# A two-block forward pass on one core: products of zeros at the start, and two operand turns moved from TensorE to block trips through memory

### What does this kernel compute?

```python
h = h + fox_mixer(rms_norm(h, mix_norm), ...)                  # first mixer: h @ w_in, heads, @ w_out
up = rms_norm(h, ffn_norm) @ w_up                              # 2048 -> 2 * 5632
y = conv_b + sum(conv_w[t] * padded[:, t:t + seq] for t in range(3))
gate, val = split(y, 2)
h = h + (silu(gate) * val) @ w_down                            # 5632 -> 2048
u = rms_norm_2(h, norm_mix_w)
z = u @ w_in                                                   # second mixer: 2048 -> 11264
...
h = rms_norm_2(h, norm_final_w)
```

### Which lines change?

Six things are changed.

1. GpSimd clears `junk` first, and TensorE multiplies it with itself three times before it waits for its first data.
2. In the first pass, x is loaded and turned later: chunk 1 between the two halves of slot 1, chunk 2 at slot 3 (into another pair of banks), chunk 3 at slot 4. ScalarE splits the first half slot ahead of the gains' copy.
3. At the end of the first feed-forward layer, chunks 0 and 1 take block trips; TensorE turns chunk 2 at the last slot and chunk 3 in the second mixer's slot 1. The first column block there sums its slots in the order 4, 5, 0, 1, 2, 3, 6, 7.
4. The last two `downs` of that layer use other banks, with other waits.
5. In the first mixer the product with the values (`mix`) stands one slot earlier.
6. In the tail VectorE adds the last chunk's second tile ahead of `gain_tile(1)`.

```diff
         BK = [(0, 1), (2, 3), (4, 5), (6, 7)]
-        D1_BANKS, D1_TURN, D1_LAST = [BK[2], BK[3], BK[2], BK[3]], [BK[0], BK[3], BK[0], BK[3]], [BK[1], BK[0], BK[1], BK[3]]
+        D1_BANKS, D1_TURN, D1_LAST = [BK[2], BK[3], BK[2], BK[3]], [BK[0], BK[3], BK[1], BK[0]], [BK[3], BK[0], BK[1], BK[3]]
         D2_BANKS, D2_LAST = [BK[1], BK[2], BK[3], BK[1]], [BK[0], BK[2], BK[3], BK[1]]
...
         gate_sig, gated = sem("gate_sig"), sem("gated")
-        zeroed, filled = sem("zeroed"), sem("filled")
+        zeroed, filled, zeros_made = sem("zeroed"), sem("filled"), sem("zeros_made")
         lv_ready, lv_done, lv_kept = sem("lv_ready"), sem("lv_done"), sem("lv_kept")
...
-        BY_BLOCK = [TN_RES1 + m for m in range(3)] + [TN_HG + n for n in range(6)] + [TN_MERGE + n for n in range(3)] + [TN_RES2 + n for n in range(3)]
+        BY_BLOCK = [TN_RES1 + m for m in range(3)] + [TN_DOWN1 + 1, TN_DOWN1 + 3] + [TN_HG + n for n in range(6)] + [TN_MERGE + n for n in range(3)] + [TN_RES2 + n for n in range(3)]
...
                   + [4 * HG_W + k * AT_W + CW for k in range(3)] + GATE_COL[3:])
+        Z2_FIRST = [4, 5, 0, 1, 2, 3, 6, 7]
+
+        def z2_rows(c, s):
+
+            return s if c else Z2_FIRST[s]
+
         HG_AT, HG_Q = [21, 56], [15, 54]
...
             after = {"mix": 4, "turn_p": 2, "score": 0, "turn_qk": -1} if last else \
-                    {"mix": 5, "turn_p": 2, "score": 0, "turn_qk": -2}
+                    {"mix": 4, "turn_p": 2, "score": 0, "turn_qk": -2}
             return [(kind, j) for kind in ("mix", "turn_p", "score", "turn_qk") for j in range(JT)
...
         hg_x, hg_t = unit(2), unit(3)
+        down1_x, down1_t = up_x, (up_t, up_f)
         y_x, y_t = (unit(2), unit(9)), (unit(13), unit(10))
...
                             continue
-                        if first and p < NCH:
-                            load(R, p, a["w1"], s * SLOT_K * P, g * CW + k * D, wait=False)
-                            c = slice(p * CW, (p + 1) * CW)
-                            sp.dma_start(resid[:, :, c], x[:, :, c]).then_inc(x_in[p], 16)
+                        if first and p <= NCH:
+                            load(R, p, a["w1"], s * SLOT_K * P, g * CW + k * D, wait=p == NCH)
+                            if p != 2:
+                                m = max(p - 1, 1)
+                                c = slice(m * CW, (m + 1) * CW)
+                                sp.dma_start(resid[:, :, c], x[:, :, c]).then_inc(x_in[m], 16)
                             continue
...
                 for s in range(SPC):
-                    load(R4, c * SPC + s, a["w2"], s * SLOT_K * P, col)
+                    load(R4, c * SPC + s, a["w2"], z2_rows(c, s) * SLOT_K * P, col)
             for n in range(NCH):
...
         def _(pe):
-            def gemm(R, p, hi, lo, kp, banks, first, last, late=None, half=None):
+            def gemm(R, p, hi, lo, kp, banks, first, last, late=None, half=None, between=None):
...
                         m.then_inc(half, 1)
+                    if between and t == 0:
+                        between()
                 m.then_inc(slot_done, 1)
-            def turn(src, n):
+            def turn(src, n, to=turn_ps):
                     for t in range(TT):
-                        m = pe.transpose(turn_ps[:, j * T + t * P:j * T + (t + 1) * P], src(t, j), ident)
+                        m = pe.transpose(to[:, j * T + t * P:j * T + (t + 1) * P], src(t, j), ident)
                 m.then_inc(turned, 1)
...
+            pe.wait_ge(zeros_made, 1)
+            for k in range(3):
+                pe.matmul(acc[:, 2, 0:T], junk[:, 0:P], junk[:, 0:T], start=True, stop=True)
             pe.wait_ge(ident_in, 16)
...
                     pe.wait_ge(turn_dve, TN_X + 1)
-                if p in (1, 2, 3):
-                    pe.wait_ge(x_in[p], 16)
-                    turn(chunk_of_resid(p), TN_X + p)
+                if p == 3:
+                    pe.wait_ge(x_in[2], 16)
+                    turn(chunk_of_resid(2), TN_X + 1, pair3)
+                if p == 4:
+                    pe.wait_ge(x_in[3], 16)
+                    turn(chunk_of_resid(3), TN_X + 2)
                 if p in (2, 4):
                     pe.wait_ge(turn_dve, TN_X + 1 + p // 2)
-                if p == 4:
+                if p == 5:
                     turn_tabs()
...
+            def turn_second():
+                pe.wait_ge(x_in[1], 16)
+                turn(chunk_of_resid(1), TN_X + 1)
+
             def cumulate():
...
                         continue
-                    gemm(R, p, A_hi, A_lo, s, BK[c % 2], s == 0, s == SPC - 1, late, z1_half if s == SPC - 1 else None)
+                    gemm(R, p, A_hi, A_lo, s, BK[c % 2], s == 0, s == SPC - 1, late, z1_half if s == SPC - 1 else None,
+                         turn_second if first and p == 1 else None)
...
                 ups1(R, i)
-                downs(R, 2 * SPC, banks, [None, None, (down1_out, 4 * i - 3), (down1_out, 4 * i - 2)], (gated, i), steps)
+                third = None if steps else (down1_out, 4 * i - 3)
+                fourth = (down1_out, 4 * i - 3) if steps else (down1_out, 4 * i - 2)
+                downs(R, 2 * SPC, banks, [None, None, third, fourth], (gated, i), steps)
...
             def down1_steps(q):
-                if q >= 3 and q % 2 == 1:
-                    m = (q - 3) // 2
-                    pe.wait_ge(down1_out, 4 * (FFN1 - 1) + m + 1)
-                    turn(chunk_of_resid(m), TN_DOWN1 + m)
+                if q == 7:
+                    pe.wait_ge(down1_out, 4 * (FFN1 - 1) + 3)
+                    turn(chunk_of_resid(2), TN_DOWN1)
-            downs(R4 - 2, 0, D1_LAST, [None, (down1_out, 4 * (FFN1 - 1) - 1), (down1_out, 4 * (FFN1 - 1) + 1), (down1_out, 4 * (FFN1 - 1))], (gated, FFN1),
+            downs(R4 - 2, 0, D1_LAST, [(down1_out, 4 * FFN1 - 6), (down1_out, 4 * FFN1 - 4), (down1_out, 4 * FFN1 - 5), (down1_out, 4 * FFN1 - 3)], (gated, FFN1),
                   down1_steps, (B_hi, B_lo))
...
                     pe.wait_ge(down1_out, 4 * FFN1)
-                    turn(chunk_of_resid(3), TN_DOWN1 + 3)
+                    turn(chunk_of_resid(3), TN_DOWN1 + 1)
                 step = hg_step(p)
...
                     pe.wait_ge(down1_out, 4 * FFN1 - 2)
-                if p in (0, 2, 4, 6):
-                    pe.wait_ge(turn_dve, TN_DOWN1 + p // 2 + 1)
+                if p in (0, 2, 4):
+                    pe.wait_ge(turn_dve, TN_DOWN1 + (1, 2, 4)[p // 2])
                 if s == 0 and c >= 2:
                     pe.wait_ge(z2_out, c - 1)
-                gemm(R4, p, A_hi, A_lo, s, BK[c % 2], s == 0, s == SPC - 1)
+                gemm(R4, p, A_hi, A_lo, z2_rows(c, s), BK[c % 2], s == 0, s == SPC - 1)
...
-            def operand(n, hi, kt, g=None):
+            def operand(n, hi, kt, g=None, src=turn_ps):
                 if g is None:
-                    m = act.activation(hi[:, kt:kt + JT, :].rearrange("p k t -> p (k t)"), turn_ps, ACT.Copy)
+                    m = act.activation(hi[:, kt:kt + JT, :].rearrange("p k t -> p (k t)"), src, ACT.Copy)
                 else:
                     for j in range(JT):
-                        m = act.activation(hi[:, kt + j, :], turn_ps[:, j * T:(j + 1) * T], ACT.Copy,
+                        m = act.activation(hi[:, kt + j, :], src[:, j * T:(j + 1) * T], ACT.Copy,
                                            scale=gain[:, g + kt + j:g + kt + j + 1])
...
             act.dma_start(mix_rows, a["rows"][0:KT, :]).then_inc(mix_in, 16)
+            act.wait_ge(w_early, 16)
+            act.activation(w_hi[:, 0, 0:CW], raw[:, 0, 0:CW], ACT.Copy).then_inc(w0_hi, 1)
             act.wait_ge(mix_turned, 1)
...
-            act.wait_ge(w_early, 16)
-            early_split(0).then_inc(w0_hi, 1)
             act.wait_ge(early_turned, 1)
...
             def first_steps(p):
-                if p in (0, 1):
-                    operand(TN_X + 2 + p, A_hi, (2 + p) * JT, G_MIX)
-                if p == 2:
-                    act.wait_ge(filled, 3)
-                if 2 <= p <= 5:
-                    square(0, p - 2)
+                if p == 1:
+                    act.wait_ge(zeros_made, 1)
+                if p in (1, 2, 5, 6):
+                    square(0, (1, 2, 5, 6).index(p))
+                if p == 3:
+                    operand(TN_X + 2, A_hi, 2 * JT, G_MIX, pair3)
+                if p == 4:
+                    operand(TN_X + 3, A_hi, 3 * JT, G_MIX)
                 if p == 2:
                                   a["w1"][:, 3 * D:3 * D + FOX_H].rearrange("(k p) n -> p k n", p=P)).then_inc(f_in, 16)
-                if p == 4:
+                if p == 5:
                     keep_tabs()
-                if p == 6:
+                if p == 7:
                     act.wait_ge(f_in, 32)
...
                     m = (q - 3) // 2
-                    operand(TN_DOWN1 + m, A_hi, m * JT, G_MIX2)
+                    if m == 2:
```

(50 more changed lines are left out.)

### What does the profiler show before the change?

The page is one execution under the profiler, slowest core; times in us unless marked ns, Lnnn a source line. Parts: engine busy times, 40 slices in busy tenths (PEclk is TensorE's granted clock), DMA queues, the critical chain, the costliest instruction groups (busy, mean ns, idle before and its releaser), DMA issues. The chain is left out here.

```text
span 2550.6 us, 32506 instructions
## 1 busy us (share of the span) xinstructions
PE 2527.9 (99%) x11468; PEld 2100.0 (82%) x11468; DVE 1642.0 (64%) x1831; ACT 1281.3 (50%) x1617; POOL 214.3 (8%) x365
## 2 busy tenths in 40 slices
PE   8999999999999999999999999999999999999998
PEld 7888888888888888888888888888888888888886
DVE  5666665776666666776776655466566656666665
ACT  5555555655555555554344545454544444444444
POOL 0111101100000000000010100000110000000000
PEclk9999999999999999999999999999999999999999
DMA  7777777877777777767565766577776777777775
GB/s 233 258 202 220 208 213 221 240 223 226 225 224 227 222 227 221 212 182 217 177 192 174 238 189 190 173 213 246 235 223 206 230 208 220 214 223 212 215 220 156
DMA packets 270391, 545.79 MB, mean 214 GB/s; under 512 B 22011, under 2 KB 23395, under 8 KB 270179
## 3 DMA queue, kind: packets, MB, share of 16 engines
q1 hardware_dynamic: 244064, 469.82, 61.5%
q0 software_dynamic: 22192, 70.28, 9.9%
q10 hardware_dynamic: 4051, 4.59, 0.5%
HBM read 508.93 MB, written 35.68 MB: 214 GB/s over the span
## 5 line engine op out<-in xcount | busy, mean ns | idle before, releaser
L1391 DVE TENSOR_TENSOR w_lo<-raw,w_hi 128x1024 fp32r<-128x1024 f32 x887 | 1079.5, 1221 | 772.3 <-ACT w_hi L880 769.0
L880 ACT ACTIVATE w_hi<-raw 128x1024 fp32r<-128x1024 f32 x887 | 938.2, 1059 | 1039.5 <-PE acc L482 957.7
L480 PE MATMUL acc<-w_hi,A_hi 128*128 128x512 f32 x1932 | 762.1, 394 | 0.7 <-DVE w_lo L1391 0.5
L481 PE MATMUL acc<-w_lo,A_hi 128*128 128x512 f32 x1932 | 752.4, 389 | 0.0
L482 PE MATMUL acc<-w_hi,A_lo 128*128 128x512 f32 x1932 | 752.4, 389 | 0.0
L482 PEld LDWEIGHTS acc<-w_hi,A_lo 128*128 128x128 f32 x1932 | 362.8, 188 | 76.2
L480 PEld LDWEIGHTS acc<-w_hi,A_hi 128*128 128x128 f32 x1932 | 362.9, 188 | 75.2 <-DVE w_lo L1391 0.7
L481 PEld LDWEIGHTS acc<-w_lo,A_hi 128*128 128x128 f32 x1932 | 363.0, 188 | 73.4
L480 PE MATMUL acc<-w_hi,B_hi 128*128 128x512 f32 x800 | 312.6, 391 | 0.0
L480 PE MATMUL acc<-w_hi,C_hi 128*128 128x512 f32 x800 | 311.4, 389 | 0.5 <-DVE resid L1438 0.5
L482 PE MATMUL acc<-w_hi,B_lo 128*128 128x512 f32 x800 | 311.3, 389 | 0.0
(11 more groups left out here) (208 smaller groups left out, 1298.0 us busy)
## 6 DMA issues: line engine op xcount, KB each, us to landing
raw<-in_up SPq DMA_DIRECT2D x304, 512.0 KB, 4.4
raw<-in_w SPq DMA_DIRECT2D x271, 512.0 KB, 4.3
raw<-in_down SPq DMA_DIRECT2D x216, 512.0 KB, 4.6
raw<-in_wo SPq DMA_DIRECT2D x64, 512.0 KB, 5.0
turn_rows<-scratch POOLq DMA_DIRECT2D x23, 512.0 KB, 3.2
scratch<-turn_rows POOLq DMA_DIRECT2D x92, 128.0 KB, 5.8
up_rows<-scratch POOLq DMA_DIRECT2D x21, 512.0 KB, 5.2
scratch<-up_rows POOLq DMA_DIRECT2D x84, 128.0 KB, 5.1
```

Of the source, the lines that this page charges most:

```text
L480: pe.matmul(o, hi[:, kt, ts], wh, start=first and kk == 0, stop=False)
L481: pe.matmul(o, hi[:, kt, ts], wl, start=False, stop=False)
L880: act.activation(w_hi[:, q % RING, :], raw[:, q % RING, :], ACT.Copy).then_inc(w_hi_ready, 1)
L1391: dve.tensor_tensor(w_lo[:, q % RING, :], raw[:, q % RING, :], f32(w_hi[:, q % RING, :]), ALU.subtract).then_inc(w_lo_ready, 1)
```

### What were the times without the change?

| | |
|---|---|
| time, median of 3 runs | 2550.81 us |
| profiled execution: time, span | 2552.38 us, 2550.6 us |
| TensorE busy in the span | 2527.9 us (99%) |
| VectorE, ScalarE busy | 1642.0 us (64%), 1281.3 us (50%) |
| first product that TensorE makes starts | 5.83 us |
| first product of the second weight slot starts | 14.61 us |
| wait of TensorE between 1076 and 1134 us that the trace names | 0.5 us, for an addition of VectorE into `resid` |
| copy of one returned chunk into A_hi (ScalarE) | 1.05 us |
| last product starts | 2537.66 us |

### Did it help?

The kernel needs nearly the same time, 0.15% more.

| | before | after |
|---|---|---|
| time, median | 2549.63 us (17 runs) | 2554.06 us (15 runs) |
| ratio after/before | | 1.0015, 95% interval 1.0009 to 1.0022 |
| profiled execution: time, span | 2552.38, 2550.6 us | 2552.7, 2550.9 us |
| last product to the end of the span | 12.9 us | 12.1 us |

The change made the kernel slower by 0.15%, 3.8 us on 2549.63. Two more executions of the changed kernel, of 6090 and 14719 us, stand far outside its others and are left out.

What follows compares the result with a forecast made beforehand. The prediction took TensorE, busy 99% of the span, as the bound. Opening +0.5, second mixer +0.8 and tail -0.7 us made +0.6 us on 2550.8; it forecast 2551.2 us, range 2547.5 to 2554.0.

Steps and rivals of the forecast that it cites:

- Opening, forecast +0.5 us: First pass over x: later loads and turns move the third slot's start; overlap later gives little back; +0.5 us.
- two cases: Third slot's start: near 18.4 us if the zeros bring the faster pace forward, near 20.4 us if not.
- The costly case: Opening with the zeros not bringing the faster pace forward: third slot starts near 20.4 us instead of 18.37 us.
- The zeros, forecast as perhaps 2 us of help: Opening: products of zeros may bring the faster pace forward, starting the second slot about 2 us sooner than 14.6 us.
- Second mixer, forecast +0.8 us: Second mixer's start: two turns leave TensorE (-1.6 us), a bank wait goes (-0.5 us), two operands come late; sum +0.8 us.
- The waits forecast at 0.9 and 2 us: Second mixer: TensorE waits about 0.9 us for the chunk turned last, about 2 us for the second trip's operand.
- Bank wait, -0.5 us: Around the second mixer's start: TensorE's 0.5 us wait for a bank, the only one listed there, should go; -0.5 us.
- Tail, -0.7 us: End of the kernel: the last addition no longer stands behind a 0.69 us multiply; -0.7 us.

### Why was the prediction right and wrong?

The forecast was 2551.2 us and no change (its terms add up to +0.6 us, which on 2550.8 makes 2551.4), and it was too low. The kernel is slower by 0.15%, which is clear of the noise. The time stands at the upper edge of the forecast range of 2547.5 to 2554.0 us: the median is 2554.06 us, 0.06 us past it, and the ratio on the median before gives 2553.5 us. It comes that near by the width of the range, not by the sum. The main cause is the new order of x's loads and turns in the opening, which makes TensorE wait for the operands made from x's chunks 1 and 2. The opening put alone into the kernel before took 2553.75 us against 2550.09, ratio 1.0013 (1.0004 to 1.0022); with its zeros and its reordered first split alone, the kernel before stayed at 1.0001 (0.9992 to 1.0010). Taken out of the changed kernel, the opening left a ratio of 1.0005 (0.9996 to 1.0014) of the change's 1.0015 (1.0009 to 1.0022).

- **Opening, forecast +0.5 us: mis-sized; it measured +3.7 us alone.** The forecast had two cases for the start of the third weight slot, unchanged if the zeros raised the clock early and 2 us later if not, and took +0.5 us with no reason given for that value. The costly case came about: 20.4 us was forecast for it, and in the profile after the slot started at 20.04 us. The step that failed is that this one start was taken as the opening's whole price. TensorE waited 2.0 us for chunk 1's operand there and, with the opening alone, 0.8 us more for chunk 2's. The moved turn also freed little: it had stood where TensorE waits for the low part of the second slot's weights (w_lo), and that wait grew from 0.5 to 1.4 us with the opening alone. In the profile after, the clock fell behind the 2.0 us wait: the products from 20.06 to 23.48 us ran at half the clock, and half of these 3.4 us is lost, an estimate of 1.7 us from those rows. The loss doesn't need that: in the traces of the opening alone and of the changed kernel without the zeros, the clock didn't fall behind the same wait. With chunk 1's turn back ahead of its slot, the third slot started at 16.62 us, but chunk 2's operand then cost 2.48 us and a slow stretch, and the time stayed at 1.0009 (1.0000 to 1.0018). The order of x's loads by itself wasn't timed; none of the new waits names a DMA.
- **The zeros, forecast as perhaps 2 us of help: none seen.** Without them the changed kernel's ratio stayed 1.0015; alone in the kernel before they made 1.0001. TensorE idles between the zeros and its first data.
- **Second mixer, forecast +0.8 us: mechanism right, size open.** The waits forecast at 0.9 and 2 us measured 0.8 and 1.5 us in the profile after. The stretch from the last turn in the feed-forward layer before it (1077.54 us in the profile before) to the first product of the recurrent scan (1189.27 us) took 111.1 to 111.7 us in three traces with the old start of the mixer and 111.9 to 112.1 us in four with the new start and the new banks: 0.2 to 1.0 us more, around the forecast. In the trace of the mixer's part alone, with the old banks, it took 114.8 us: chunk 1 came back late from its trip through memory, the second wait was 2.58 us, and the clock fell for 3.4 us behind it. Neither was in the sum. Timed, that kernel took 2552.24 us against 2550.11, 2.1 us more, with an interval that still holds 1 (0.9998 to 1.0016). The clock fell there in one of five traces; how often it does in the timed runs isn't known.
- **Bank wait, -0.5 us: gone, but not shown to be the new banks' doing.** The 0.53 us wait isn't in the trace after. It isn't in two traces with the old banks either (the zeros alone, the mixer alone).
- **Tail, -0.7 us: as forecast.** From the last product to the end took 12.9 us before and 12.1 us after, and 12.1 us in every trace with this part.
- **Left out of the sum:** two gains. With the product with the values one slot earlier in the first mixer, the stretch from the first product of the forget gates (39.77 us in the profile before) to that last turn in the feed-forward layer took 1036.7 us in four traces, against 1037.5 to 1037.8 us in the four without. And a wait of TensorE of 0.7 us for VectorE at 1432.42 us, in the second block's attention, is in all three traces with the old start of the second mixer (0.6 to 1.1 us) and in none of the five with the new one; why is open.

Opening and mixer alone add up to 5.8 us by the medians, 1.4 us more than the changed kernel's 4.4 us. Each of these figures is known only to about 2 us, so the remainder says little, though gains of that size stand in the traces. What else the timed runs of the changed kernel pay isn't traced: its profiled execution, of 2552.70 us, was 1.4 us under its median. A late trip, as with the mixer alone, would fit, but isn't shown.

### What carries over to other kernels?

On an engine that is 99% busy, moving a turn pays only if the operand is still ready in time: count from the turn's start to the end of both operand halves (4.3 to 4.5 us here, and 7.1 us for a chunk whose copies stood behind squares and splits on ScalarE), and compare that with the products that stand between. Ask too whether the place that the turn leaves was waiting time anyway. Price a wait of 2 us of TensorE at the wait plus what the lower clock may cost behind it, here up to 1.7 us more. Dummy products ahead of the data gained nothing here, where TensorE paused between them and the real ones.

### What did the runs show of the hardware?

- The clock fell to half after idle stretches of 1.96, 2.48 and 2.58 us, and not behind 0.79 and 1.49 us in the profile after. But behind a wait of 1.96 us with the opening alone, and one without the zeros, it didn't fall: the same idle time can cost the clock or not.
- The same kernel's clock rises at different times. With the opening of before, the granted clock rose at 12.03, 11.95 and 10.00 us in three traces. With the three products of zeros it rose at 4.20 and 4.89 us in two traces, to fall again at 7.61 and 8.30 us, and not before 10.12 and 13.24 us in two others.
- The same trip through memory takes different times. GpSimd waited between 5.54 and 6.83 us for the store in five traces, and the last load back landed 4.4 to 6.6 us after its issue; with the slowest load, in the trace of the mixer alone, ScalarE waited 0.98 us for it, and in the others under 0.1 us.
